# Delta rule: the inverse of the 64-token blocks by five squaring visits and one Newton step, in place of five Newton steps

### Which function is being tuned?

```python
def unit_lower_inverse(lmat):
    eye = jnp.eye(C, dtype=jnp.float32)      # C = 64
    nil = -lmat
    inv = eye + nil
    powk = nil
    for _ in range(int(math.log2(C)) - 1):   # 5 rounds
        powk = jnp.matmul(powk, powk)
        inv = jnp.matmul(inv, eye + powk)
    return inv
...
    tinv = unit_lower_inverse(lmat)
    u = jnp.einsum('bnhij,bnjhd->bnihd', tinv, vb)
    w = jnp.einsum('bnhij,bnjhd->bnihd', tinv, kb * eg)
```

### Which lines change?

Five Newton steps become four parts. First, PE runs five squaring blocks (`square(k)`). Each works on the current power of N, its transpose, and the running sum S of powers, all held side by side in one buffer (`powers`, `cell`). Block 0 makes N squared and its transpose (16 matmuls), blocks 1 and 2 make power, transpose and sum (24 each), block 3 transpose and sum (16), block 4 the sum alone (8). After blocks 0 to 3 ACT copies two or three of these out in one instruction and DVE adds the identity to the transpose (`one_more`), which the next block needs. After block 4 ACT copies the sum in four instructions. Then one Newton step follows as before (residual, copy, product, L683's operation). DVE's `more(4 + k)`, formerly ahead of step k's closing operation, now stands behind `one_more` of round k; the last visit's `sums(1, 1)` moves from round 1 to round 2, and the decay products of `attn` and `pw` move with it. Ahead of the first block DVE now copies the turned N, makes three small sums (`one_and`), and then does what it did before. The units of filler are the same in number: 2, 2, 2, 2, 1 behind the squaring blocks and 1, 1 behind the Newton step's two in a full visit (before: ten times 1 and a last 2 in place of the last 1); 2, 2, 2, 1, 1 and 1, 1 in the last visit (before: ten times 1).

```diff
+SQUARINGS = 5
-FILL_FULL = dict(turned=8, normed=2, products=2, n_turned=1, residual=(1, 1, 1, 1, 1), step=(1, 1, 1, 1, 2), uw=2,
+FILL_FULL = dict(turned=8, normed=2, products=2, n_turned=1, squared=(2, 2, 2, 2, 1), residual=1, step=1, uw=2,
-FILL_LAST = dict(turned=7, normed=2, products=2, n_turned=1, residual=(1, 1, 1, 1, 1), step=(1, 1, 1, 1, 1), uw=2,
+FILL_LAST = dict(turned=7, normed=2, products=2, n_turned=1, squared=(2, 2, 2, 1, 1), residual=1, step=1, uw=2,
...
 (ScalarE)
-            for k in range(5):
-                act.wait_ge(sem("inv_ready"), 6 * v - 5 + k)
-                for c in range(2):
-                    act.activation(inv_far[CH * (1 - c):CH * (2 - c)], by_half(inv)[CH * c:CH * (c + 1), 1], ACT.Copy)
-                act.wait_ge(sem("residual"), 5 * v - 4 + k)
-                act.activation(by_half(resid), two_banks(RESID_BANKS), ACT.Copy).then_inc(sem("resid_copied"), 1)
+            for k in range(SQUARINGS - 1):
+                act.wait_ge(sem("squared"), SQUARINGS * v - (SQUARINGS - 1) + k)
+                c0, n = ((POWER, 2), (POWER, 3), (POWER, 3), (POWER_T, 2))[k]
+                act.activation(powers(c0, n), ps[:, RESID_BANKS[0]:RESID_BANKS[1] + 1, c0:c0 + 2 * CH * n],
+                               ACT.Copy).then_inc(sem("powers_copied"), 1)
                 if k == 0:
                     begin(0)
                 more(6 + k)
+            act.wait_ge(sem("squared"), SQUARINGS * v)
+            made = ps[:, RESID_BANKS[0]:RESID_BANKS[1] + 1, SUM:SUM + 2 * CH]
+            act.activation(powers(INV)[:, 0], made[:, 0], ACT.Copy)
+            act.activation(powers(SUM)[:, 1], made[:, 1], ACT.Copy)
+            for c in range(2):
+                ins = act.activation(powers(INV)[half_rows(c), 1], made[half_rows(1 - c), 1], ACT.Copy)
+            ins.then_inc(sem("powers_copied"), 1)
+            more(10)
+            act.wait_ge(sem("residual"), v)
+            act.activation(powers(RESID), two_banks(RESID_BANKS), ACT.Copy).then_inc(sem("resid_copied"), 1)
...
 (VectorE)
+            dve.wait_ge(sem("n_turned"), v)
+            dve.tensor_copy(powers(POWER), by_half(ps[:, 5, :])).then_inc(sem("power_ready"), 1)
+
+            def one_and(dst, r, src):
+                dve.tensor_tensor(dst.rearrange("p (h n) -> p h n", h=2), src.rearrange("p (h n) -> p h n", h=2),
+                                  ident_p[r].unsqueeze(1).broadcast_to([r.stop - r.start, 2, CH]), ALU.add)
+            one_and(powers(SUM)[:, 0], slice(0, P), by_half(ps[:, 5, :])[:, 0])
+            for c in range(2):
+                r = half_rows(1 - c)
+                one_and(powers(SUM)[half_rows(c), 1], r, by_half(ps[:, 5, :])[r, 1])
             dve.tensor_tensor(packed(low_m), four_times(ident_p), packed(pw), ALU.subtract)
-            dve.wait_ge(sem("n_turned"), v)
-            dve.tensor_tensor(packed(inv), packed(ps[:, 5, :]), four_times(ident_p),
-                              ALU.add).then_inc(sem("inv_ready"), 1)
             if last:
                 sums(0, 1)
             more(3)
...
-            for k in range(5):
-                more(4 + k)
-                if 1 <= k < DN_TAPS:
-                    taps(0, (k,))
-                dve.wait_ge(sem("inv_product"), 5 * v - 4 + k)
-                dve.scalar_tensor_tensor(by_half(inv), by_half(inv), 2.0, two_banks(STEP_BANKS), ALU.mult,
-                                         ALU.subtract).then_inc(sem("inv_ready"), 1)
+            for k in range(SQUARINGS - 1):
+                dve.wait_ge(sem("powers_copied"), SQUARINGS * v - (SQUARINGS - 1) + k)
+                dve.tensor_tensor(one_more.rearrange("p (s h n) -> p s h n", s=2, h=2),
+                                  powers(POWER_T).rearrange("p s (h n) -> p s h n", h=2),
+                                  ident_p.unsqueeze(1).unsqueeze(1).broadcast_to([P, 2, 2, CH]),
+                                  ALU.add).then_inc(sem("power_ready"), 1)
                 dve.drain()
                 if k == 0:
...
+                if last and k == 2:
                     sums(1, 1)
+                more(4 + k)
+                if 1 <= k < DN_TAPS:
+                    taps(0, (k,))
+            dve.wait_ge(sem("far_decayed"), v)
+            for h in range(2):
+                r, of = half_rows(h), slice(2 * h, 2 * h + 2)
+                dve.tensor_tensor(halves(attn)[r, of, 1 - h, :], far(ps[:, 7, :])[r, of, :], far(e2)[r, of, :],
+                                  ALU.mult)
+            for m in range(4):
+                r = half_rows(1 - m // 2)
+                ins = dve.scalar_tensor_tensor(far(pw)[r, m, :], far(e2)[r, m, :], vec[r, 10, m:m + 1],
+                                               far(ps[:, 7, :])[r, m, :], ALU.mult, ALU.mult)
+            ins.then_inc(sem("attn_ready"), 1)
+            dve.drain()
+            more(8)
+            dve.wait_ge(sem("inv_product"), v)
+            dve.scalar_tensor_tensor(powers(INV), powers(INV), 2.0, two_banks(STEP_BANKS), ALU.mult,
+                                     ALU.subtract).then_inc(sem("inv_ready"), 1)
...
 (TensorE)
+            def square(k):
+                for h in range(2):
+                    for i in (POWER, POWER_T, SUM):
+                        if k == SQUARINGS - 2 and i == POWER or k == SQUARINGS - 1 and i != SUM or k == 0 and i == SUM:
+                            continue
+                        for s in range(2):
+                            for c in range(2):
+                                m, of, to = 2 * s + h, rows(c ^ s & k), rows(c ^ s & (k + 1))
+                                power = cell(POWER, m, of)
+                                power_t = cell(POWER_T, m, of) if k else packed(pw)[of, m, :]
+                                if i == POWER:
+                                    left, right = power_t, power
+                                elif i == POWER_T:
+                                    left, right = power, power_t
+                                else:
+                                    left, right = packed(one_more)[of, m, :], cell(SUM, m, of)
...
+                                ins = pe.matmul(ps[to, RESID_BANKS[s], i + CH * h:i + CH * (h + 1)], left, right,
+                                                start=first, stop=True, skip_group_check=True)
+                return ins
...
-            for k in range(5):
-                hold(pe, sem("inv_ready"), 6 * v - 5 + k)
-                residuals().then_inc(sem("residual"), 1)
-                more(fill["residual"][k])
-                hold(pe, sem("resid_copied"), 5 * v - 4 + k)
-                products().then_inc(sem("inv_product"), 1)
-                more(fill["step"][k])
+            for k in range(SQUARINGS):
+                hold(pe, sem("power_ready"), SQUARINGS * v - (SQUARINGS - 1) + k)
+                square(k).then_inc(sem("squared"), 1)
+                more(fill["squared"][k])
+            hold(pe, sem("powers_copied"), SQUARINGS * v)
+            residuals().then_inc(sem("residual"), 1)
+            more(fill["residual"])
+            hold(pe, sem("resid_copied"), v)
+            products().then_inc(sem("inv_product"), 1)
+            more(fill["step"])
```

More of the change, by code:

```diff
@@ L223, in trunk @@
         summed = scr[:, 2:4, :].rearrange("p a (b n) -> p a b n", b=2)
-        (q_s, k_s, v_s, z_s, attn, _, _, kbeg, kdec, vb, pw, resid, u_m, e1, e2, vs, gb, eg_row) = (
+        (q_s, k_s, v_s, z_s, attn, _, _, kbeg, kdec, vb, pw, _, u_m, e1, e2, vs, gb, eg_row) = (
             scr[:, i, :] for i in range(18))
-        inv, o_m, low_m = v_s, e1, e1
-        inv_far = v_s[:, 4 * CH:6 * CH]
+        o_m, low_m, one_more = e1, e1, e1[:, 4 * CH:8 * CH]
         v_new, state = vs[:, 0:256], vs[:, 256:512]
@@ L252, in half_rows, with powers, cell @@
             return slice(CH * b, CH * (b + 1))
+        POWER, POWER_T, SUM, INV = (2 * CH * i for i in range(4))
+        RESID = POWER
+        def powers(c0, n=1):
+            return scr[:, 2:12:9, c0:c0 + 2 * CH * n]
+        def cell(c0, m, r):
+            c0 += CH * (m % 2)
+            return scr[r, 2 if m < 2 else 11, c0:c0 + CH]
         def by_half(ap):
@@ L691, in delta_dve @@
                                           ALU.mult)
[L692 to L704, removed]
-                    sums(1, 1)
+                if last and k == 2:
+                    sums(1, 1)
+                more(4 + k)
[16 more added lines that the diff above has]
+                                     ALU.subtract).then_inc(sem("inv_ready"), 1)
+            dve.drain()
             more(9)
@@ L844, in u_and_w @@
                             m, to = 2 * h + t, rows(c ^ t)
-                            pe.matmul(ps[to, 3 if t else 5, m * P:(m + 1) * P], chunk(inv, c)[:, m, :],
+                            pe.matmul(ps[to, 3 if t else 5, m * P:(m + 1) * P], cell(INV, m, rows(c)),
                                       vb[rows(c), m * P:(m + 1) * P], start=h == 0, stop=True, skip_group_check=True)
@@ L848, in u_and_w @@
```

(32 more changed lines are left out.)

1 line of the change is left out of this document (removed).

### Where does the old version spend its time?

How to read it: one execution, slowest core, us unless ns; L and a number is a source line. 1 busy time by engine, 2 the same in 40 slices (tenths; PEclk the granted TensorE clock), 3 DMA queues, 4 the chain that set the end, 5 groups by cost and what they waited for, 6 DMA issues and landing times.

```text
span 2239.3 us, 36945 instructions
## 1 busy us (share of the span) xinstructions
PE 2222.8 (99%) x13544; PEld 1902.1 (85%) x13544; DVE 1617.0 (72%) x2422; ACT 1115.0 (50%) x1600; POOL 40.3 (2%) x55
## 2 busy tenths in 40 slices
PE   9999999999999999999999999999999999999998
PEld 8888878888888888888888888788888888888886
DVE  6888866877777778555578887668777777775545
ACT  6566555544444444444465566464444444444443
POOL 0000010000000000000000000100000000000000
PEclk9999999999999999999999999999999999999999
DMA  8544455555555555555544444556555555555553
GB/s 254 168 134 151 131 167 173 188 187 188 188 188 189 189 189 208 199 200 192 194 151 151 151 131 132 162 174 210 187 187 187 187 187 187 187 206 188 193 199 132
DMA packets 295945, 401.31 MB, mean 179 GB/s; under 512 B 9384, under 2 KB 269634, under 8 KB 284098
## 3 DMA queue, kind: packets, MB, share of 16 engines
q1 hardware_dynamic: 295572, 400.22, 54.3%
q10 hardware_dynamic: 302, 0.13, 0.0%
HBM read 398.24 MB, written 2.10 MB: 179 GB/s over the span
## 4 chain that ended last, share of the span: by engine, by line
PE 92%; DVE 4%; ACT 2%; DVEq 1%; issue 1%; DMA 0%; POOL 0%; ACTq 0%; POOLq 0%
PE ps L1807 29%; PE ps L1813 14%; PE ps L1788 10%; PE ps L1847 10%; PE ps L1790 10%; PE ps L1789 10%; PE ps L1849 5%; DVE w_lo L1399 1%; ACT w_hi L1167 1%; DVEq L1599 1%; PE ps L893 1%; DVE scratch L558 0%; DVE h_both L1421 0%; ACT scratch L422 0%; PE ps L882 0%
## 5 line engine op out<-in xcount | busy, mean ns | idle before, releaser
L1167 ACT ACTIVATE w_hi<-raw 128x1024 fp32r<-128x1024 f32 x740 | 781.0, 1060 | 960.9 <-PE ps L1813 523.7
L1399 DVE TENSOR_TENSOR w_lo<-raw,w_hi 128x1024 fp32r<-128x1024 f32 x744 | 895.8, 1224 | 441.5 <-ACT w_hi L1167 435.5
L1807 PE MATMUL ps<-h_both,w_hi 128*128 128x512 f32 x2816 | 885.0, 396 | 0.9 <-DVE h_both L1421 0.9
L1813 PEld LDWEIGHTS ps<-h_both,w_lo 128*128 128x128 f32 x2816 | 529.0, 188 | 125.1
L1813 PE MATMUL ps<-h_both,w_lo 128*128 128x256 f32 x2816 | 553.2, 278 | 0.0
L1807 PEld LDWEIGHTS ps<-h_both,w_hi 128*128 128x128 f32 x2816 | 428.6, 189 | 1.3 <-issue 1.3
L1847 PE MATMUL ps<-h_both,w_hi 128*128 128x512 f32 x1152 | 418.7, 405 | 0.0
L1788 PE MATMUL ps<-w_hi,h_both 128*128 128x512 f32 x960 | 376.0, 392 | 2.9 <-DVE w_lo L1399 2.8
L1790 PE MATMUL ps<-w_hi,h_both 128*128 128x512 f32 x960 | 373.7, 389 | 0.0
L1789 PE MATMUL ps<-w_lo,h_both 128*128 128x512 f32 x960 | 373.6, 389 | 0.0
L1849 PE MATMUL ps<-h_both,w_lo 128*128 128x256 f32 x1152 | 322.3, 280 | 0.0
(11 more groups left out here) (245 smaller groups left out, 1173.8 us busy)
## 6 DMA issues: line engine op xcount, KB each, us to landing
raw<-in_ffn_w_up SPq DMA_DIRECT2D x88, 2048.0 KB, 8.0
raw<-in_ffn_w_down SPq DMA_DIRECT2D x44, 2048.0 KB, 8.0
raw<-in_w_in SPq DMA_DIRECT2D x37, 2048.0 KB, 8.3
raw<-in_w_out SPq DMA_DIRECT2D x64, 512.0 KB, 6.3
x<-in_x SPq DMA_DIRECT2D x8, 256.0 KB, 6.1
raw<-in_w_in SPq DMA_DIRECT2D x4, 512.0 KB, 7.0
scratch<-in_norm_mix_post SPq DMA_DIRECT2D x2, 1024.0 KB, 9.4
scratch<-in_norm_ffn_post SPq DMA_DIRECT2D x2, 1024.0 KB, 9.9
```

The costliest lines, as they stand in the source:

```text
L1167: act.activation(weight_part(w_hi, q, s), raw_part(l, q, s), ACT.Copy).then_inc(hi_done, 1)
L1399: dve.tensor_tensor(weight_part(w_lo, q, s), raw_part(l, q, s), weight_part(w_hi, q, s).bitcast(F32), ALU.subtract).then_inc(lo_done, 1)
L1807: pe.matmul(ps[:, up_bank(q - P_UP, i), :], w_hi[:, own(q, s), c:c + P], h_both[:, k, :, :].rearrange("p a n -> p (a n)"), start=k == 0, s ...
L1813: return pe.matmul(ps[:, up_bank(q - P_UP, i), 0:T], w_lo[:, own(q, s), c:c + P], h_hi[:, k, :], start=False, stop=True, skip_group_check= ...
```

### How long did it take before?

| | |
|---|---|
| device time, median of 3 runs | 2242.13 us (2242.13 to 2242.28) |
| the profiled execution | 2241.07 us, its span 2239.3 us |
| PE busy | 2222.8 us, 99% of the span |
| DVE, ACT, POOL busy | 1617.0, 1115.0, 40.3 us (72%, 50%, 2%) |
| granted TensorE clock, mean | 0.999 |

### Faster or slower?

New time over old: 1.0053, so slower.

The changed kernel takes 2253.66 us (median of 5 runs, 2253.40 to 2255.63) against 2242.26 for the kernel before (median of 5); the ratio is 1.0053, 95% interval 1.0042 to 1.0064. It is slower, by 11.4 us or 0.5%. The profiled execution took 2253.40 us, 12.3 more than the profiled one of before.

What follows compares the result with a forecast made beforehand. PE was taken as the bound, so its waits add directly. Full visits +6.0 and last visits +5.7, block savings included, gave 11.7 on 2241.07, 2252.8; with the median 1.06 higher, 2253.8 us, range 2249 to 2259.5.

Steps and rivals of the forecast that it cites:

- What bounds the kernel: PE, busy 2222.8 of 2239.3 us: its work or waiting adds one for one; DVE and ACT are free until PE waits.
- The blocks: PE's small matmul blocks: 48 more instructions at 0.015 us, three fewer interruptions at 0.34, so -0.3 us a visit.
- rivals of 0.030: Instructions in long PE blocks take 0.030 us, not 0.015: +4.3, 2258.1 us; 5 in 100 for every rate above 0.02.
- the Trainium skill's 25 ns: Matmul starts on PE never closer than about 25 ns: sum 2.9 us higher; within the 5 in 100 for slow blocks.
- that of the free matmuls: PE's extra matmuls add no time and no unit waits: -6.1, 2236.0 us; 3 in 100.
- Unit 16 of the full visits: PE filler waits 1.8 us for DVE's place 5 sum behind one_more, at 4.17 from block start; four visits +6.0 us.
- The last visit: Waits at units 16 and 18, less 1.0 of old waiting and 0.3 of blocks; two visits +5.7 us.
- Unit 18: Last visit, behind square(3): waits 2.65 us for place 7's lo_part behind one_more of round 3, 3.3 from block start.
- Unit 16: Last visit, behind square(2): second quarter waits for sums(1, 1) behind one_more of round 2, 1.4 plus 0.1 us.
- What was costed at nothing: ACT's four sum copies, one_and, ACT's residual copy and DVE's work after the last product: zero, with small upper ends.
- The clock: Last visits: idle PE at unit 18 lowers the clock, +1.4 to +3.4 us in each, about 2259; 15 in 100.
- waits in the last visits alone: Only last visits wait, full ones do not: about 2248 us; 10 in 100 for only one kind of visit waiting.

Runs made afterwards that it cites:

- the second experiment: Changed kernel with the last visit's sums(1, 1) at the end of round 1, not behind one_more of round 2: 2252.57 us, ratio 1.0047.
- the tuned version: Changed kernel with place 5's sum, the last visit's sums(1, 1) and three low halves and one activation split moved earlier on DVE: 2237.19 us, ratio 0.9977.
- the first two experiments: Changed kernel with full visits' pair 1 tile 0 sum at place 4, not 5: 2246.12 us; separately, with last visit's sums(1, 1) at round 1's end: 2252.57 us.

### Why was the prediction right, point by point?

**What bounds the kernel.** Right: PE's busy time grew by 0.3 us and the span by 12.3; everything lost is waiting and clock (the waits that are new or longer add up to 12 us in the list above).

**The blocks.** The mechanism is right, the saving somewhat larger than forecast. Beyond 16 instructions the rate holds: filler follows a block of 32 after 0.63 us and one of 48 after 0.86 (219.84 to 220.70), 0.0147 each. The interruption is 0.37 and not 0.34, by the experiment that adds them. So a visit gains 48 x 0.0147 - 3 x 0.37 = -0.40, and not -0.3; a full visit without waits shows just that (23.53 to 23.12). The rivals of 0.030 and of the Trainium skill's 25 ns ("TensorE: Matmul & The Clock Gate", section "Wait — 56ns, not 53.3ns?"), and that of the free matmuls, fall with the same rows.

**Unit 16 of the full visits.** Right in place, chain and size: each step of the chain is in the rows within 0.08 us (ACT at 1.00 from the block's start against 1.01, its copy 0.82 against 0.81, the sum ending at 4.11 against 4.03), unit 16 at 4.25 against 4.17. Removing it gave 2.0 a visit against 1.8. The two errors cancel in the visit: +1.6 measured, +1.5 forecast.

**The last visit.** Unit 18 is right: 3.28 from the block's start, against 3.3. Unit 16 was counted 0.3 too long: its second quarter starts 2.90 us behind the block's start, and I had 3.2. ACT's copy began 1.06 us after the block's start (285.23), not 1.27, because ACT's instructions there start 0.1 before the one ahead of them ends (the split at 284.71, the copy ahead of it ends at 284.82), while in the rows that I took the earlier trace rows they followed 0.02 to 0.03 behind; why they differ is open. And I took the wait for one; it is two, 0.46 for the split activations and 0.57 for the late sum, as the second experiment and the tuned version show. So it costs 1.2 and not 1.5, and with the block's saving of 0.4 and 0.9 us of old waits that went, it is +2.59 in all against +2.85.

**What was costed at nothing** was nothing: no wait of PE stands behind ACT's four copies (0.28 us for 128 columns, shorter than the 0.38 that the other end was worked out from), the first `one_and` or the residual's copy. Waits of this kind came only once others were gone: place 8's low half in the last visit, and without the Newton step the copy for the next delta block.

**The rivals.** The clock, at 15 in 100, was no rival but an addition, and it came true in part: in the profiled execution once in two last visits, in those of the first two experiments both times, for 1.48 us (27.11 against 25.63). It lies at the lower end of the range that was given for it, 1.4 to 3.4, for whose bounds the prediction names no row. That the total still agrees with 2253.8 is therefore partly luck: the waits and blocks make 4 x 1.6 + 2 x 2.59 = 11.6, the clock adds 1.5 in this execution, and the untouched rest of the span took 0.8 off, 12.3 in all. The median of before lies 1.2 us above its profiled execution and that of the changed kernel only 0.3 above its own, which brings 12.3 down to 11.4, where the prediction took one shift of 1.06 for both. Why only some executions have the fall stays open. One price among the rivals is wrong by the prediction's own terms: with waits in the last visits alone the sum is 2 x 3.15 - 1.8 = +4.5, 2246.6 us and not about 2248. Nothing else hangs on it.

**The sum.** 11.4 us by the medians and 12.3 by the profiled executions; 11.7 forecast.

### What carries over to other kernels?

When a chain of small steps is hidden behind filler, write down for each piece of filler what it needs, and from which queue. Fewer, longer round trips leave that filler more room on PE, but whatever another engine queues behind the round trip is now later by its whole length, and work that needs nothing from it belongs ahead of the wait. A wait that is taken away shows the next one; so price a version only after its order has been made for it, the old one too.

### What did the runs show of the hardware?

- The instructions of small fp32 matmuls (64x64, two instructions each) that go round the four quadrants start 0.0147 us apart on average, through blocks of 48; leaving and re-entering the 128x128 filler costs 0.37 us, as much as 25 of them.
- PE standing still for 2.3 to 2.6 us let the clock fall to 1.2 GHz in nine of ten such waits in four profiled executions (four of four in the old steps with the new order, one of two in the changed kernel, two of two in each of the first two experiments), and cost 1.3 to 1.5 us each time. Waits of 1.7 us never did, in 16 cases in four profiled executions. Ten matmuls of constants in the wait prevented it in both visits of the profiled execution, and all five runs kept a granted clock of 0.999.
- A copy out of PSUM by ACT takes 0.28, 0.38, 0.60 and 0.81 us for 128, 256, 512 and 768 columns.
